# Weight stream in transfers of two units instead of one, in a four-layer decoder trunk

### What does this kernel compute?

```python
def reference(x, p, ...):
    h = x
    for i in range(2):
        hn = rms_norm(h, norm_mix_g[i])
        h = h + (gla_mixer(hn, ...) if i % 2 == 0 else sgu_mixer(hn, ...))
        h = h + hier_moe(rms_norm(h, norm_ffn_g[i]), ...)   # 16 experts, 1024 -> 512 -> 1024, two per token
        h = h + (p[i] @ ple_w_up[i]) * sigmoid(rms_norm(h, norm_ple_g[i]) @ ple_w_gate[i])
    return rms_norm(h, final_norm_g)
```

### What does the change do?

One transfer fills two slots.

From unit 6 on, SyncE waits until both units that held a pair of slots are used, then issues one transfer of 2 MB into both. Its end is counted on the semaphore of the pair's even slot, and ScalarE waits for that semaphore for either unit. The first six units are loaded one by one as before. The number and size of the slots are unchanged.

```diff
             with sp.Fori(1, turns) as n:
-                for s in range(RAW):
-                    src = weight_stream[bass.ds(n * RAW + s, 1)].rearrange("u p f -> p (u f)")
-
-                    sp.wait_ge(S["unit_used"], n * RAW + s - RAW + 1)
-                    sp.dma_start(raw[:, s, :], src).then_inc(raw_loaded[s], 16)
-            for u in range(turns * RAW, UNITS):
-                sp.wait_ge(S["unit_used"], u - RAW + 1)
-                sp.dma_start(raw[:, u % RAW, :], weight_stream[u]).then_inc(raw_loaded[u % RAW], 16)
+                for s in range(0, RAW, 2):
+                    src = weight_stream[bass.ds(n * RAW + s, 2)].rearrange("u p f -> p u f")
+
+                    sp.wait_ge(S["unit_used"], n * RAW + s - RAW + 2)
+                    sp.dma_start(raw[:, s:s + 2, :], src).then_inc(raw_loaded[s], 16)
+            for u in range(turns * RAW, UNITS, 2):
+                s = u % RAW
+                sp.wait_ge(S["unit_used"], u - RAW + 2)
+                sp.dma_start(raw[:, s:s + 2, :], weight_stream[u:u + 2].rearrange("u p f -> p u f"))\
+                    .then_inc(raw_loaded[s], 16)
...
                 if self.high:
                     turns = u // RAW if isinstance(u, int) else self.turns(slot_of)
-                    self.eng.wait_ge(raw_loaded[rs], 16 * turns + 16)
+                    pair = rs if isinstance(u, int) and u < RAW else rs // 2 * 2
+                    self.eng.wait_ge(raw_loaded[pair], 16 * turns + 16)
```

### What does the profiler show before the change?

How to read it: one execution, slowest core, us unless ns; L and a number is a source line. 1 busy time by engine, 2 the same in 40 slices (tenths; PEclk the granted TensorE clock), 3 DMA queues, 4 the chain that set the end, 5 groups by cost and what they waited for, 6 DMA issues and landing times.

```text
span 1399.6 us, 16671 instructions
## 1 busy us (share of the span) xinstructions
PE 1309.5 (94%) x5965; PEld 1058.4 (76%) x5965; DVE 910.4 (65%) x974; ACT 771.5 (55%) x863; POOL 235.6 (17%) x186
## 2 busy tenths in 40 slices
PE   5999999989999999589999999998899999997867
PEld 4778778868888888477888888887788888883356
DVE  4562355689989999575235744347999999990065
ACT  4753244367777777456347222234677777770164
POOL 0000000113433332210000000001143334311020
PEclk9999999899999999889999999998999999999979
DMA  8221122369999999733223213233999999996431
GB/s 318 91 91 60 61 90 78 129 228 366 381 380 383 381 381 381 291 125 133 82 100 120 91 61 123 75 120 126 332 378 401 373 393 359 375 365 245 181 121 60
DMA packets 53882, 308.83 MB, mean 221 GB/s; under 512 B 10712, under 2 KB 11040, under 8 KB 21312
## 3 DMA queue, kind: packets, MB, share of 16 engines
q1 hardware_dynamic: 37008, 260.13, 48.8%
q0 software_dynamic: 15088, 35.34, 6.9%
q10 hardware_dynamic: 1728, 12.58, 2.2%
HBM read 302.77 MB, written 24.12 MB: 234 GB/s over the span
## 4 chain that ended last, share of the span: by engine, by line
PE 71%; DMA 3%; DVE 2%; issue 1%; ACT 1%; POOL 0%; POOLq 0%; ACTq 0%; SPq 0%; DVEq 0%
PE bank L263 21%; PE bank L265 20%; PE bank L264 20%; PE bank L780 2%; PE bank L708 2%; PE bank L431 2%; DMA XG<-hn,gather_col 1%; PE bank L792 1%; PE bank L833 1%; DMA Y<-y 1%; PE bank L743 1%; DMA raw<-in_weight_stream 1%; DMA y<-Y,scatter_col 1%; DVE WL L338 0%; ACT WH L326 0%
## 5 line engine op out<-in xcount | busy, mean ns | idle before, releaser
L338 DVE TENSOR_TENSOR WL<-raw,WH 128x2048 fp32r<-128x2048 f32 x218 | 494.3, 2285 | 65.9 <-ACT WH L326 64.9
L263 PE MATMUL bank<-WH,XTH 128*128 128x512 f32 x1216 | 489.6, 403 | 15.6 <-DVE XTL L1296 6.7
L326 ACT ACTIVATE WH<-raw 128x2048 fp32r<-128x2048 f32 x218 | 416.9, 1918 | 158.1 <-DMA raw<-in_weight_stream 103.9
L264 PE MATMUL bank<-WL,XTH 128*128 128x512 f32 x1216 | 478.3, 393 | 0.0
L265 PE MATMUL bank<-WH,XTL 128*128 128x512 f32 x1216 | 478.2, 393 | 0.0
L263 PEld LDWEIGHTS bank<-WH,XTH 128*128 128x128 f32 x1216 | 231.3, 190 | 63.9 <-DVE WL L338 8.6
L265 PEld LDWEIGHTS bank<-WH,XTL 128*128 128x128 f32 x1216 | 231.0, 190 | 50.2
L264 PEld LDWEIGHTS bank<-WL,XTH 128*128 128x128 f32 x1216 | 231.5, 190 | 46.4
L342 DVE SCALAR_TENSOR_TENSOR WL<-raw,gain_cols,WH 128x512 fp32r<-128x512 f32 x96 | 64.7, 746 | 84.7 <-ACT WH L332 84.7
L263 PE MATMUL bank<-WH,ATH 128*128 128x512 f32 x256 | 104.6, 409 | 3.6 <-DVE ATL L1636 3.6
L264 PE MATMUL bank<-WL,ATH 128*128 128x512 f32 x256 | 102.1, 399 | 0.0
(11 more groups left out here) (249 smaller groups left out, 1292.0 us busy)
## 6 DMA issues: line engine op xcount, KB each, us to landing
raw<-in_weight_stream SPq DMA_DIRECT2D x242, 1024.0 KB, 7.3
WX<-in_weight_stream ACTq DMA_DIRECT2D x8, 1024.0 KB, 9.8
Y<-y POOLq DMA_DIRECT2D x12, 512.0 KB, 5.7
hn<-HN POOLq DMA_DIRECT2D x8, 512.0 KB, 2.9
WOV<-in_weight_stream ACTq DMA_DIRECT2D x4, 1024.0 KB, 13.7
H<-in_x SPq DMA_DIRECT2D x4, 512.0 KB, 9.1
gain<-in_gains POOLq DMA_DIRECT2D x4, 512.0 KB, 3.7
WOV<-y POOLq DMA_DIRECT2D x4, 512.0 KB, 8.0
```

Of the source, the lines that this page charges most:

```text
L263: pe.matmul(dst, ah, bh, start=start, stop=False)
L264: pe.matmul(dst, ah, bl, start=False, stop=False)
L326: last = self.eng.activation(WH[:, ss, :], raw[:, rs, :], ACT.Copy)
L338: last = self.eng.tensor_tensor(WL[:, rs, :], raw[:, rs, :], WH[:, ss, :], ALU.subtract)
```

### How fast was the old version?

| | |
|---|---|
| median of three runs | 1405.33 us (1404.64 to 1406.14) |
| the profiled execution's own time | 1401.43 us |
| its span in the profile | 1399.6 us |
| TensorE busy | 1309.5 us, 94% of the span |
| VectorE, ScalarE busy | 910.4 us (65%), 771.5 us (55%) |
| chain of work that ended last, share on TensorE | 71% |
| stream transfers by SyncE | 242 of 1024 KB, median 7.3 us from issue to landing |
| read and written in DRAM | 302.77 MB and 24.12 MB |

### Faster or slower?

New time over old: 1.0698, so slower.

| | before | after |
|---|---|---|
| median | 1404.99 us (1398.99 to 1406.14, 4 runs) | 1499.25 us (1498.06 to 1504.0, 4 runs) |
| ratio | | 1.0698, 95% interval 1.0675 to 1.0721 |
| span of the profiled execution | 1399.6 us | 1496.5 us |

The kernel became slower by 94 us. The page of the changed kernel: busy time, then the DMA engines by slice, then the chain that ended last.

A forecast was written before the change was run, and what follows sets the result against it. TensorE, busy without a gap beside DMA engines at 98%, was taken to bound the expert stages. Lateness of 0.3 us plus 0.6 us, over about 30 experts, adds 27 us to 1405 us: predicted 1430 us, between 1409 and 1462 us.

The forecast's parts named there:

- the stage and the direction: The change acts in the two expert stages and makes the kernel slower; slower by over 0.2% had chance 0.83.
- nothing on the path is removed: On the path to the end the change saves nothing, as SyncE's issues were never waited for.
- TensorE's clock stays full: In the expert stages TensorE's clock was expected to stay full, as the gaps are short.
- the slack of 2.9 us: Expert stages before: 14.9 us from issue to TensorE's need, less 12.0 us of landing and splits, about 2.9 us.
- the pair's landing of 7.8 us: Expert stages: a pair lands like its odd unit before, 7.8 us or somewhat more, as DMA engines work without pause.
- the sum of 0.9 us per expert: Expert stages: 0.3 us late at medians plus 0.6 us more, lost once per expert; about 30 experts lose 27 us.
- The 0.6 us that the prediction added for queueing and gathers: Expert stages: estimated extra per ring turn for VectorE's other work between splits and for gathers delaying transfers.
- The rival that was named: Expert stages: pair lands in about 7 us, slack just kept, time stays 1405 us; chance within 0.2% was 0.12.

### Why the direction was right and the size wrong

**What happened.** The change made the kernel 94 us slower (1499.25 against 1404.99 us, ratio 1.0698), nearly all of it in the two expert stages, where an expert takes 20.45 us instead of 17.88 us. The cause is that the even unit of each pair becomes usable too late. Two neighbouring slots are now filled by one transfer; the even one of the two units is issued one unit time (2.98 us) later, as it waits for its partner's slot, and its split waits for the partner's data. With single transfers of 1 MB and the later issue alone the kernel lost 41 us, with the wait for the partner's data alone 35 us, and with both, but still in transfers of 1 MB, it took 1504.22 us, the whole loss. Where the pairs carried half their bytes and landed in 5.2 us instead of about 9, an expert took 18.04 us, nearly as before.

**Right: the stage and the direction.** The prediction said that the change acts only where six units make an expert and TensorE runs without a gap, and that dense stages hide the later issue. Up to 230 us, in the first mixer, TensorE's busy time did not move, and between the two expert stages only about 5 us were lost. It also said that nothing on the path is removed, since SyncE's issues were never waited for, and that TensorE's clock stays full; in the steady stretch from 330 to 540 us the granted clock is 1.00 in both kernels, the 2.4 GHz level. That a late issue and a joint landing overdraw a slack is what happened; both the slack and the landing were sized wrongly.

**Wrong: the slack of 2.9 us.** It was counted as 14.9 us from issue to TensorE's use, less 7.8 us of landing and 4.2 us of splitting. The splits had less: in the kernel before, in ten experts of the first stage, they end 2.3 us ahead of their use in the median, and 1.07 us in the worst case, as handovers and VectorE's other work lie between the landing and the end of the split. And the split is not the only thing that has to be in time. ScalarE and VectorE work through their programs in order, and on VectorE, behind the split of the next expert's first unit, stand the operation that forms `AG` (0.68 us) and the two that form `XTL`, the rest of the gathered tokens (1.28 us), which TensorE needs for the same matmul. In the kernel before, one expert's `XTL` is done at 410.62 us and TensorE starts on it at 411.30 us, 0.68 us of slack; over ten experts of each stage the medians are 1.05 and 1.5 us. With the later issue alone, a landing of 10.3 us instead of some 8 us left TensorE idle for 1.83 us there, waiting for `XTL`. In the changed kernel the two stages were held up in different places. In the first one the gaps before its matmuls ended with a split of weights (22.4 us, against 4.2 us with `XTL`), so there it was the split's own slack that was overdrawn. In the second one they ended with `XTL` (20.8 us, against 4.1 us). With the small operations put ahead of that split, the changed kernel fell to 1484.39 us, 15 of the 94 us less, most of it gained in the second stage, and the gaps that end with `XTL` fell to 2.9 us, though the same order costs the kernel before 0.7%.

**Wrong: the pair's landing of 7.8 us.** The prediction took it to be that of the odd unit before, because DMA engines that never pause finish the same bytes at the same time. But they did pause: their share fell from 99% to 89%, and the pair landed after 9.0 us (median; up to 11.1). The size of the transfer is not the reason, as two single transfers, issued together, gave the same: with the later issue alone the odd units landed after 9.1 us in the median, where they took 7.8 us before. That the pauses between issues cause it is a reading; no run separates it.

**Wrong: the sum of 0.9 us per expert,** which follows from both: it measured 2.6 us. From the rows, the data of an even unit comes 2.98 us later in issue and 9.0 - 7.8 = 1.2 us later in landing, 4.2 us in all. Against a median slack of 2.3 us for its split that leaves 1.9 us, and against the smallest, 1.07 us, 3.1 us; the measured 2.6 us lie between. This is an estimate, and how the loss divides between the two terms was not separated. The 0.6 us that the prediction added for queueing and gathers were an estimate that no run measured by itself.

**The rival that was named** (the pair lands in about 7 us, the slack is just kept, and the time stays) did not happen. With half the bytes the pair landed in 5.2 us, and an expert took nearly its old time.

The Trainium skill, in "DMA: Bandwidth & Descriptors", section "Bandwidth", has single transfers, issued from GpSimd, gaining rate with size (78% efficiency at 1 MB, 97% at 16 MB). Here, with SyncE's transfers and several of them in flight, it did not pay: from 330 to 540 us the stream moved 0.386 MB per us of busy DMA engines in 1 MB transfers and 0.381 MB in 2 MB transfers. The same page's "Rules for kernel authors" advise issuing a DMA early and waiting on its semaphore late; this case agrees, since the change did both the other way round and lost 94 us.

### What carries over to other kernels?

Pairing transfers over a ring of fixed size costs one unit time at each end: the issue waits for the last slot, and the first unit waits for the last byte. Before changing a prefetch, measure the slack of its landing, unit by unit and not from medians, up to the consumer of the data and also up to the first thing that any engine in the chain does behind it in program order; an "idle before" on a split is harmless only as long as what stands behind that split has time. A DMA share near 100% does not say that landings stay as they are when the issues are moved: here they grew from 7.8 to 9.0 us as the share fell to 89%.

### What did the runs show of the hardware?

With the same bytes, two transfers of 1 MB issued 0.5 us apart landed after 6.6 and 8.6 us in the pair shown, and after 7.0 and 9.1 us in the median of thirty such pairs, where transfers of the steady stream, issued about 3 us apart, landed after 7.8 us (6.4 to 8.8 us). One transfer of 2 MB landed after 9.0 us, about as long as the second of the two. That the first gained from a queue that had drained, and the second paid for standing behind it, is a reading. A pair of 1 MB in all landed after 5.2 us (median), with the DMA engines busy at 0.60 instead of 0.89.
